# Reordered short-convolution stage, start-up and hybrid-mixer operands in a two-block decoder kernel

### What does this kernel compute?

```python
def _short_conv_mixer(x, w_in, conv_w, w_out):
    b_gate, c_gate, h = jnp.split(x @ w_in, 3, axis=-1)
    return (b_gate * _causal_dwconv(c_gate * h, conv_w)) @ w_out

def first_block(x, ...):                       # i = 0: short conv, i = 1: latent attention
    for i in range(DEPTH):
        m, j = i % N_MIXERS, i // N_MIXERS
        if m == 0:
            y = _short_conv_mixer(x, sc_w_in[j], sc_conv_w[j], sc_w_out[j])
        elif m == 1:
            y = _mla_mixer(x, mla_w_dq[j], mla_g_q[j], ...)
...
        x = _layer_norm(ALPHA * x + y, ln_mix_g[i], ln_mix_b[i])
        x = _layer_norm(ALPHA * x + _sq_relu_mlp(x, ff_w1[i], ff_w2[i]), ln_ff_g[i], ln_ff_b[i])

def second_block(x, ...):
    for i in range(DEPTH_2):
        x = x + 0.5 * swiglu(rms_norm(x, ffn1_norm[i]), ...)
        x = x + hybrid_mixer(x, mix_norm[i], w_in[i], ...)
        x = x + 0.5 * swiglu(rms_norm(x, ffn2_norm[i]), ...)
    return rms_norm(x, final_norm)

# hybrid_mixer: z, xbc, dt, q, k, v = split(rms_norm(x) @ w_in)
#   xbc = silu(causal_depthwise_conv(xbc)); y = rms_norm(ssd_chunked(xbc, dt) * silu(z))
#   att = chunked_rel_attention(q, k, v); return concat([y, att]) @ w_out
```

### What was edited?

Short convolution: the product of chunk c with `sc_w_out` comes two chunks later instead of one, so the slabs stand in another order (loads, roundings, remainders and products alike), and the ten multiplications of zeros ahead of chunk 1 are gone. Start: the first slab is loaded, rounded and split by output columns (the first 128, then the rest) instead of by rows, and the first three slabs are multiplied high x high, high x low, low x high, each part waiting only for its own operand. ScalarE copies the transposed convolution weights out of their bank before it rounds slab 4. GpSimd loads the first layer norm's rows once slab 3 has been used. Latent attention: the first query product waits for two of the three groups of latent operands, and the second output product moves from head step 7 to 8. Hybrid mixer: the rows of tile 0 are turned ahead of `keys_queries(1)`, without a wait for the decays, and those of tile 1 after it; the normed scan outputs are turned half by half, and their first product waits for two of the four groups.

```diff
@@ -105,6 +105,7 @@
     S_SC = 0
+    DOWN = [S_SC + n for n in (9, 13, 14, 15)]
     S_FF = [S_SC + N_SC, S_SC + N_SC + N_FF + N_MLA]
@@ -285,6 +286,10 @@
+        def columns(a, f):
+            return a[:, 0, :].rearrange("p (k n) -> p k n", k=KD)[:, :, f * P:(f + 1) * P]
@@ -336,20 +341,19 @@
             m = S_SC
-            for c in range(SC_CHUNKS + 1):
+            for c in range(SC_CHUNKS + 2):
                 for part in range(3 if c < SC_CHUNKS else 0):
...
                     f0 = part * D + c * CHUNK_F
-                    k0 = 0
+                    n0 = 0
                     if m == 0:
-                        k0 = KD // 2
-                        sp.dma_start(raw3(m, KD, CHUNK_F)[:, 0:k0, :], w_in[:, 0:k0, f0:f0 + CHUNK_F])\
-                            .then_inc(first_landed, 16)
-                    load(m, raw3(m, KD, CHUNK_F)[:, k0:, :], w_in[:, k0:, f0:f0 + CHUNK_F])
+                        n0 = P
+                        sp.dma_start(raw3(m, KD, CHUNK_F)[:, :, 0:n0], w_in[:, :, f0:f0 + n0]).then_inc(first_landed, 16)
+                    load(m, raw3(m, KD, CHUNK_F)[:, :, n0:], w_in[:, :, f0 + n0:f0 + CHUNK_F])
                     m += 1
-                if c:
+                if c >= 2:
                     place_free(m)
-                    load(m, raw3(m, CT, D), w_out[:, c - 1, :, :])
+                    load(m, raw3(m, CT, D), w_out[:, c - 2, :, :])
                     m += 1
@@ -510,6 +514,7 @@
+            pool.wait_ge(slab_used, 4)
             norm_rows(1, (gain[:, :], t["ln_mix_g"][0], D), (bias[:, :], t["ln_mix_b"][0], D))
@@ -670,14 +675,18 @@
             act.wait_ge(first_landed, 16)
-            copy(weight_hi[:, 0, 0:SLAB // 2], raw[:, 0, 0:SLAB // 2]).then_inc(first_hi, 1)
+            copy(columns(weight_hi, 0), columns(raw, 0)).then_inc(first_hi, 1)
             act.wait_ge(landed[0], landed_at[0])
-            copy(weight_hi[:, 0, SLAB // 2:], raw[:, 0, SLAB // 2:]).then_inc(hi_done, 1)
+            copy(columns(weight_hi, 1), columns(raw, 1)).then_inc(hi_done, 1)
             for m in range(1, RING):
...
             m = S_SC
-            for c in range(SC_CHUNKS + 1):
+            for c in range(SC_CHUNKS):
+                if c == 0:
+                    act.wait_ge(cols_turned, 1)
+                    copy(cols[:, :], up[3][:, 0:ROWS]).then_inc(cols_ready, 1)
+                    act.wait_ge(cols_ready, 1)
                 if c < SC_CHUNKS:
@@ -688,10 +697,6 @@
                     round_slab(m + 1 + RING)
-                    if c == 0:
-                        act.wait_ge(cols_turned, 1)
-                        copy(cols[:, :], up[3][:, 0:ROWS]).then_inc(cols_ready, 1)
-                        act.wait_ge(cols_ready, 1)
                     act.wait_ge(sc["ch_made"], c + 1)
@@ -700,15 +705,19 @@
                             .then_inc(sc["conv0"], 1)
+                    if c >= 2:
+                        round_slab(m + 2 + RING)
+                        act.wait_ge(slab_used, DOWN[c - 2] + 1)
                     act.wait_ge(sc["y_made"], c + 1)
...
                          tmp_d[:, :].rearrange("p (f n) -> p f n", f=CT)).then_inc(sc["y_hi"], 1)
-                    round_slab(m + 2 + RING)
+                    if c < 2:
+                        round_slab(m + 2 + RING)
                     m += 3
-                if 0 < c < SC_CHUNKS:
-                    if c < SC_CHUNKS - 1:
-                        round_slab(m + RING)
+                if c == 2:
+                    round_slab(m + RING)
                     m += 1
+            round_slab(m + RING)
@@ -990,10 +999,14 @@
             keys_queries(0)
-            for g in range(4):
-                act.wait_ge(hy["xs_ps"], g + 1)
-                copy(y_tok[:, g // 2, g % 2 * HALF:(g % 2 + 1) * HALF], acc[:, g, :]).then_inc(hy["xs_out"], 1)
+            def rows_out(tile):
+                for h in range(2):
+                    act.wait_ge(hy["xs_ps"], 2 * tile + h + 1)
+                    copy(y_tok[:, tile, h * HALF:(h + 1) * HALF], acc[:, 2 * tile + h, :]).then_inc(hy["xs_out"], 1)
+            rows_out(0)
             keys_queries(1)
+            rows_out(1)
             for g in range(SSD_GROUPS):
@@ -1035,7 +1048,7 @@
                 act.wait_ge(hy["y_ps_t"], g + 1)
-                copy(xh[:, 4 * (g % 2):4 * (g % 2) + 4, (g // 2) * P:(g // 2 + 1) * P],
+                copy(xh[:, 4 * (g // 2):4 * (g // 2) + 4, (g % 2) * P:(g % 2 + 1) * P],
                      up[g][:, :].rearrange("p (k n) -> p k n", k=4)).then_inc(hy["y_hi"], 1)
@@ -1150,9 +1163,9 @@
             dve.wait_ge(first_hi, 1)
-            rest(weight_lo[:, 0, 0:SLAB // 2], raw[:, 0, 0:SLAB // 2], weight_hi[:, 0, 0:SLAB // 2]).then_inc(first_lo, 1)
+            rest(columns(weight_lo, 0), columns(raw, 0), columns(weight_hi, 0)).then_inc(first_lo, 1)
             dve.wait_ge(hi_done, 1)
-            rest(weight_lo[:, 0, SLAB // 2:], raw[:, 0, SLAB // 2:], weight_hi[:, 0, SLAB // 2:]).then_inc(lo_done, 1)
+            rest(columns(weight_lo, 1), columns(raw, 1), columns(weight_hi, 1)).then_inc(lo_done, 1)
             for m in range(1, RING):
@@ -1177,15 +1190,18 @@
                 vec.tensor_tensor(tmp_d[:, :], b_bank[:, :], tmp_c[:, :], ALU.mult).then_inc(sc["y_made"], 1)
+                if c >= 2:
+                    split_slab(m + 2 + RING)
                 dve.wait_ge(sc["y_hi"], c + 1)
...
                      hh[:, CT * (c % 2):CT * (c % 2) + CT, :]).then_inc(sc["chunk"], 1)
-                split_slab(m + 2 + RING)
+                if c < 2:
+                    split_slab(m + 2 + RING)
                 m += 3
-                if c:
-                    if c < SC_CHUNKS - 1:
-                        split_slab(m + RING)
+                if c == 2:
+                    split_slab(m + RING)
                     m += 1
+            split_slab(m + RING)
             layer_norm(1, S_SC + N_SC - 1, 32, "tok")
@@ -1469,18 +1485,21 @@
-            for g in range(4):
-                tile, h = g // 2, g % 2
-                dve.wait_ge(hy["xs_out"], g + 1)
-                hd = tile * SSD_HEADS + 8 * h
-                vec.tensor_tensor(heads(xdt[:, tile, h * HALF:(h + 1) * HALF]), heads(acc[:, g, :]),
-                                  per_head(dt[:, hd:hd + 8]), ALU.mult).then_inc(hy["xdt"], 1)
-                if g == 1:
-                    dve.wait_ge(hy["decays"], 1)
-                    dve.wait_ge(hy["xdt"], 2)
-                    vec.tensor_tensor(heads(xdt_end, SSD_HEADS), heads(xdt[:, 0, :], SSD_HEADS),
-                                      per_head(dt_work[:, 7, 0:SSD_HEADS], SSD_HEADS), ALU.mult).then_inc(hy["cb"], 1)
+            def dt_rows(tile):
+                for h in range(2):
+                    g = 2 * tile + h
+                    dve.wait_ge(hy["xs_out"], g + 1)
+                    hd = tile * SSD_HEADS + 8 * h
+                    vec.tensor_tensor(heads(xdt[:, tile, h * HALF:(h + 1) * HALF]), heads(acc[:, g, :]),
+                                      per_head(dt[:, hd:hd + 8]), ALU.mult).then_inc(hy["xdt"], 1)
+            dt_rows(0)
+            dve.wait_ge(hy["decays"], 1)
+            dve.wait_ge(hy["xdt"], 2)
+            vec.tensor_tensor(heads(xdt_end, SSD_HEADS), heads(xdt[:, 0, :], SSD_HEADS),
+                              per_head(dt_work[:, 7, 0:SSD_HEADS], SSD_HEADS), ALU.mult).then_inc(hy["cb"], 1)
             split_slab(HQK + 1 + RING)
+            dt_rows(1)
@@ -1540,15 +1559,15 @@
             split_slab(HZ + 3 + RING)
-            for tile in range(TILES):
-                y = y_tok[:, tile, :]
-                dve.wait_ge(hy["rstd"], tile + 1)
-                for c in HALVES:
+            for c in HALVES:
+                for tile in range(TILES):
+                    y = y_tok[:, tile, :]
+                    dve.wait_ge(hy["rstd"], tile + 1)
                     vec.scalar_tensor_tensor(y[:, c], y[:, c], rstd[:, tile:tile + 1], gain2[:, c], ALU.mult, ALU.mult)\
...
             for g in range(4):
-                tile, f = g // 2, g % 2
+                tile, f = g % 2, g // 2
                 dve.wait_ge(hy["y_hi"], g + 1)
@@ -1584,28 +1603,38 @@
-            def up_product(m, bank, b=None):
+            def up_product(m, bank):
+                for f in range(CT):
+                    ins = up_block(bank[:, f * TOKENS:(f + 1) * TOKENS], m, f * P, CHUNK_F, KD)
+                ins.then_inc(slab_used, 1)
+            def first_product(m, bank):
...
                     dst = bank[:, f * TOKENS:(f + 1) * TOKENS]
-                    if b is None:
-                        ins = up_block(dst, m, f * P, CHUNK_F, KD)
-                        continue
                     w_h, w_l = [[w[:, m % RING, k * CHUNK_F + f * P:k * CHUNK_F + f * P + P] for k in range(KD)]
                                 for w in (weight_hi, weight_lo)]
+                    if m == 0 and f == 0:
+                        pe.wait_ge(operand_high, 4)
+                        pe.wait_ge(operand_low, 1)
```

(88 more changed lines are left out.)

### What did one profiled run look like?

One profiled execution on the slowest core, in us unless ns is written; L12 is line 12 of the kernel. 1 busy time (PEld: TensorE's weight loads), 2 busy tenths in 40 slices (PEclk: granted clock), 3 DMA queues, 4 the chain that ended last, 5 costly groups with the idle time before them and its releaser, 6 DMA issues.

```text
span 1121.6 us, 15439 instructions
## 1 busy us (share of the span) xinstructions
PE 1086.0 (97%) x6164; PEld 945.4 (84%) x6166; DVE 694.3 (62%) x771; ACT 541.7 (48%) x631; POOL 55.1 (5%) x105
## 2 busy tenths in 40 slices
PE   8998999999999999999989999999989999999997
PEld 7997888888988788888868888889988778888886
DVE  4666755565775766565666555546966766655552
ACT  4543544444366354444355444445646736444442
POOL 1000000000200100000010000000040110000000
PEclk9999999999999999999989999999999999999999
DMA  9745655655572475666636565555664164655531
GB/s 330 253 163 176 220 192 187 192 188 165 140 241 62 169 242 188 196 194 197 190 114 226 188 192 185 181 155 174 188 211 144 58 191 165 225 188 187 187 113 37
DMA packets 139233, 201.71 MB, mean 180 GB/s; under 512 B 9144, under 2 KB 114848, under 8 KB 139184
## 3 DMA queue, kind: packets, MB, share of 16 engines
q1 hardware_dynamic: 135872, 190.20, 53.0%
q0 software_dynamic: 3312, 10.83, 3.0%
HBM read 199.95 MB, written 1.06 MB: 179 GB/s over the span
## 4 chain that ended last, share of the span: by engine, by line
PE 88%; DVE 7%; ACT 3%; issue 1%; POOL 1%; DVEq 0%; POOLq 0%; ACTq 0%
PE up L1621 22%; PE up L1624 12%; PE acc L1632 11%; PE acc L1633 11%; PE acc L1635 11%; PE up L1582 3%; PE up L1584 3%; PE up L1583 3%; PE acc L1744 2%; DVE weight_lo L1063 2%; PE acc L1752 2%; PE acc L1745 2%; PE up L1687 1%; ACT weight_hi L604 1%; DVE tmp_b L1454 1%
## 5 line engine op out<-in xcount | busy, mean ns | idle before, releaser
L1063 DVE TENSOR_TENSOR weight_lo<-raw,weight_hi 128x2048 fp32r<-128x2048 f32 (+4 forms) x184 | 410.4, 2236 | 141.4 <-ACT weight_hi L604 141.3
L604 ACT ACTIVATE weight_hi<-raw 128x2048 fp32r<-128x2048 f32 (+4 forms) x184 | 342.7, 1869 | 147.5 <-PE acc L1635 132.0
L1621 PE MATMUL up<-x_parts,weight_hi 128*128 128x512 f32 x1088 | 271.5, 391 | 0.0
L1621 PEld LDWEIGHTS up<-x_parts,weight_hi 128*128 128x128 f32 x1088 | 198.5, 188 | 37.5
L1632 PE MATMUL acc<-weight_hi,hh 128*128 128x512 f32 x480 | 187.6, 391 | 3.0 <-DVE hl L1063 3.0
L1633 PE MATMUL acc<-weight_lo,hh 128*128 128x512 f32 x480 | 187.4, 391 | 0.0
L1624 PEld LDWEIGHTS up<-x_parts,weight_lo 128*128 128x128 f32 x1088 | 148.4, 190 | 10.6
L1624 PE MATMUL up<-x_parts,weight_lo 128*128 128x256 f32 x1088 | 151.7, 282 | 0.0
L1635 PE MATMUL acc<-weight_hi,hl 128*128 128x512 f32 x480 | 151.2, 389 | 0.0
L1582 PE MATMUL up<-x_parts,weight_hi 128*128 128x256 f32 x396 | 113.7, 287 | 1.1 <-ACT arena L604 0.6
L1583 PE MATMUL up<-x_parts,weight_hi 128*128 128x256 f32 x396 | 112.0, 283 | 0.0
(11 more groups left out here) (244 smaller groups left out, 1056.7 us busy)
## 6 DMA issues: line engine op xcount, KB each, us to landing
raw<-in_ff_w SPq DMA_DIRECT2D x64, 1024.0 KB, 5.5
raw<-in_ffn_w_down SPq DMA_DIRECT2D x22, 1024.0 KB, 4.8
raw<-in_ffn_w_gate SPq DMA_DIRECT2D x20, 1024.0 KB, 5.3
raw<-in_ffn_w_up SPq DMA_DIRECT2D x20, 1024.0 KB, 5.3
raw<-in_w_in SPq DMA_DIRECT2D x14, 1024.0 KB, 5.8
raw<-in_sc_w_in SPq DMA_DIRECT2D x11, 1024.0 KB, 8.8
raw<-in_w_out SPq DMA_DIRECT2D x6, 1024.0 KB, 4.9
raw<-in_sc_w_out SPq DMA_DIRECT2D x4, 1024.0 KB, 5.6
```

The costliest lines, as they stand in the source:

```text
L604: return nc.scalar.activation(dst, src, ACT.Copy, **kw)
L1063: return vec.tensor_tensor(dst, whole, high.bitcast(F32), ALU.subtract)
L1621: mm(bank.rearrange("p (a n) -> p a n", a=2), w_h[k], x_parts[:, k, :, :], start=k == 0, stop=k == KD - 1, skip_group_check=True)
```

### What were the times without the change?

| | us |
|---|---|
| median of 3 runs (lowest, highest) | 1123.33 (1123.1, 1123.95) |
| the profiled execution's own time | 1123.4 |
| span of its trace | 1121.6 |
| TensorE busy in the span | 1086.0 (97%) |
| VectorE busy | 694.3 (62%) |
| ScalarE busy | 541.7 (48%) |
| GpSimd busy | 55.1 (5%) |

### What was expected?

TensorE, busy for 97% of the span, bounds the kernel. 6.3 us through the short convolution and about 8 us in hybrid mixer and attentions make about 14 us; less 1.5 us gives 1110.8 us, range 1107.0 to 1115.5.

### Did it help?

Change in run time: -1.2%.

The changed kernel took 1111.84 us (median of 4; 1111.57 to 1112.06) against 1123.64 us for the kernel before on the same chip (1123.1 to 1127.73): 11.8 us less. The medians alone give a ratio of 0.9895; the recorded ratio is 0.9884 with a 95% interval of 0.9867 to 0.99, so the gain is clear of the noise. The time lies in the forecast range, 1.0 us above the forecast 1110.8 us. The profiled execution took 1111.94 us, its span is 1110.1 us, 11.5 us shorter.

What follows compares the result with a forecast made beforehand.

Steps and rivals of the forecast that it cites:

- The start: Kernel start: with high x high first, TensorE needs only the rounding, not the remainder, and starts about 1.2 us sooner.
- The ten multiplications of zeros: Ahead of chunk 1: they do no useful work and chunk 1's weights are ready, so 2.1 us come off in full.
- The wait for the low part of the short convolution's last chunk: End of the short convolution: an output product of about 5.4 us now lies ahead and covers the 3.0 us wait.
- The hybrid mixer's transposes: Tile 0's transposes and the key/query product fill the 4.0 us wait for exponentials; some 1.6 us more return from the clock.
- reserve of 1.5 us: Taken off the sum for gains that come up against ScalarE or VectorE in the attention steps: 1.5 us.
- The scan outputs half by half: Hybrid mixer: the half-by-half order of the scan outputs takes out about 1.3 us.
- The smaller waits in the two attentions: Both attentions: smaller waits of TensorE come off, perhaps 1 us.
- The way to a slower kernel: First chunks: shorter first-load pieces land late, ScalarE leaves the ring late, TensorE stalls; about 1127 us, chance of slower 0.03.

### Why was the prediction right?

The forecast was 12.5 us less than the 1123.33 us of the kernel before, in a range of 1107.0 to 1115.5 us; 11.8 us were measured. The main cause is the first 101 us, the start and the short convolution, where TensorE lost two waits, a stretch at the lower clock and ten multiplications of zeros: the first layer norm's first turned tile comes 8.1 us sooner in the trace, of 11.5 us at the end. With these parts alone changed, the latent attention and the hybrid mixer being left as before, the kernel took 1115.51 us against 1126.12 us.

- **The start, forecast at 1.2 us.** TensorE starts behind ScalarE's rounding at 9.70 us instead of behind VectorE's remainder at 11.21 us, 1.5 us sooner (in the five other traces with the new start at 9.41 to 10.05 us). Beside that the granted clock was 1.00 (2.4 GHz) from 11 to 14 us where it had been 0.50 (1.2 GHz), and that gave another 1.35 us (the second slab's product starts 2.86 us sooner in all). The forecast left the clock out here. With the old start put back the span was 2.4 us longer. Not all of it can be counted on: with the same new start and an idle time of 1.9 us, another execution ran at 0.50 from 11 to 14 us. The slabs behind it hardly took it back: the second slab's product began at 15.69 us with its high part, ahead of that slab's remainder, which was done at 17.54 us, and lost some 0.2 us at the part that needs it.
- **The ten multiplications of zeros, forecast at 2.1 us.** Put back, they delayed the first turned tile by 2.17 us, counted from the first product. The term was right.
- **The wait for the low part of the short convolution's last chunk, forecast at 3.0 us.** It is gone from the trace. The output product of chunk 1, 24 multiplications, now stands in front, and VectorE's low part of the last chunk (91.20 to 91.89 us) is done 1 us before TensorE asks for it (92.88 us), though ScalarE rounds that chunk only once that product is over. With the products put back to one chunk behind, the wait of 3.01 us was back, but the kernel took 1117.0 us, and the trace shows some 6 us at the lower clock behind the wait; the first turned tile was 5.8 us late. In the profiled execution of the kernel before the clock had stayed up. The term was right for that trace and too small for an execution whose clock falls behind the wait.
- **The hybrid mixer's transposes, forecast at 4.0 us of wait and 1.6 us of clock.** At the transposes this came true: with them the lead grew by 5.7 us. But 4.0 us of it were given back at once, and this is the step that was wrong. The forecast had the wait filled and, but for a reserve of 1.5 us, nothing new behind it. In the trace TensorE came to the product that needs VectorE's masked products 2.1 us before they were done (820.26 us), and behind this wait the clock fell to 0.50 up to 824 us, where four multiplications took 3.27 us of the chain instead of 1.72 us. The masked products still hung on the same exponentials by another way: ScalarE rounds the next slab only behind them, and from that slab's remainder at 809.93 us VectorE worked for 10.3 us almost without a break, with the remainder of one more slab between the two tiles' rows. In the kernel before, VectorE had been ready 1.3 us before TensorE. Net the early transposes bring 1.5 us in the traces: with them put back together the span was 1.6 us longer. Of the 4.0 us the wait is 2.1 us; the rest is the clock and can fail to come: with the zeros put back the same wait left it at 1.00. The reserve of 1.5 us that the forecast took off for such things was too small by some 2.5 us.
- **What stands behind that wait.** With VectorE's slab moved behind the masked products the 2.1 us and the lower clock went, and the last keys came 4.0 us sooner (5.0 us, of which 1.0 us was there before); but the kernel took 1111.6 us, no less. VectorE then waited 1.52 us for sums that GpSimd loads, TensorE 2.0 us for VectorE, and the clock was at 0.50 for 10 us, which cost the most: 3.9 us of a lead of 5.0 us. That the wait brought it isn't shown: with the zeros put back the clock was at 0.50 for some 7 us in the same place, behind waits of 0.45 and 0.75 us. Ahead of that load GpSimd has four multiplications and eight loads of the bias. That a kernel with this chain shortened would be faster wasn't tried.
- **The scan outputs half by half, forecast at 1.3 us.** The wait of 1.3 us is gone, and a second wait of 0.55 us for the normed outputs came; 0.7 us are left. **The smaller waits in the two attentions, forecast at 1 us,** brought 1.0 us between the first turned tile and the second block. In the hybrid mixer's attention TensorE's wait of 0.9 us for the keys went too, but brought nothing: the lead was 10.8 us at the copy of the last keys and 10.8 us at the last scan product.
- **The way to a slower kernel,** late slabs by the shorter pieces and by the rounding that ScalarE holds back, did not come. The first half slab's rounding began at 8.50 us instead of 8.86 us, and slab 4's remainder, needed from about 33 us, was done at 28.7 us.

In short the terms ahead of the first layer norm were right or too small, and the term of the hybrid mixer's transposes was too large by 4.0 us. That the total came out within 1.0 us is in part luck: the 1.65 us not counted at the start made up for most of the 2.5 us that the reserve missed.

### What carries over to other kernels?

Moving work in front of a wait moves the wait to the next thing that the other engines owe: before counting an idle time as won, follow each engine's own queue up to TensorE's next request, and look for slab work that stands ahead of a small result which TensorE needs. Putting each output product one chunk later pays at the end of the stage, where a whole product (24 multiplications, 5.4 us) then covers the last chunk's wait, here with 1 us to spare. A wait of TensorE should be counted with its clock: here 3 us of idle time cost 3.0 us in one execution and 5.8 us in another, and 2.1 us of idle time cost 4.0 us in one and 2.1 us in another.

### What did the runs show of the hardware?

- **The clock behind a short idle time differs from trace to trace.** Ahead of the first product TensorE was idle for 1.8 to 2.2 us in six traces with the new start; in five of them the granted clock stayed at 1.00, in one it was 0.50 from 11 to 14 us. Both traces with the old start, idle for 3.03 us, have the 0.50. In these three traces TensorE fell idle at 8.1 to 8.2 us and began again at 10.05 us or later; in the other five it fell idle at 7.5 to 7.7 us and began again by 9.70 us. Which of this decides about the clock isn't shown. Idle for 3.01 us ahead of the last chunk's product, it kept the clock once and lost it once. The wait of 2.1 us in the hybrid mixer lost it in three traces and kept it in one, the one with the zeros back, which then ran at 0.50 from 841 to 847.7 us behind waits of less than 0.8 us. Executions of one kernel differ too: with VectorE's slab moved one took 1110.64 us at a mean granted clock of 0.994 and another 1114.81 us at 0.990. The Trainium skill ("TensorE: Matmul & The Clock Gate", section "What's actually happening") states that the number of cold multiplications at a kernel's start varies between runs of one kernel. The traces and times here agree with that as far as they go.
- **A remainder of a slab took 3.13 us beside two of GpSimd's multiplications.** VectorE forms such a remainder in 2.29 us elsewhere, and at 816.07 us with the slab moved it took 2.27 us. The long one, at 815.13 us in the changed kernel, ran entirely beside GpSimd's third and fourth multiplications of 128x512. The fourth took 3.09 us, where the fourth took 1.04 us in the kernel before; all four took 8.76 us instead of 6.71 us. VectorE's timeline and GpSimd's in the changed kernel, then GpSimd's in the kernel before:

```profile
809.93 2.29 DVE L1076 TENSOR_TENSOR weight_lo<-raw,weight_hi 128x2048 fp32r<-128x2048 f32 x1 [2.37 <-ACT weight_hi L609]
815.13 3.13 DVE L1076 TENSOR_TENSOR weight_lo<-raw,weight_hi 128x2048 fp32r<-128x2048 f32 x1
```

```profile
810.40 8.76 POOL L566 TENSOR_TENSOR normed<-normed,arena 128x512 f32<-128x512 f32 x4 [6.52 <-ACT normed L609]
```

```profile
819.46 6.71 POOL L561 TENSOR_TENSOR normed<-normed,arena 128x512 f32<-128x512 f32 x4 [6.51 <-ACT normed L604]
```

  The Trainium skill ("GPSIMD Engine Reference", section "1. Specifications") says that GpSimd shares its SBUF interfaces with VectorE and contends with VectorE's instructions that have two SBUF inputs. The remainder is one, and the trace agrees: 0.84 us longer for it, some 2 us for GpSimd. The 3.13 us stand in all four traces in which this remainder falls beside these two multiplications. But it isn't always VectorE that loses: the remainder at 809.93 us ran beside GpSimd's first multiplication and took its usual 2.29 us, while that multiplication took 2.73 us. The 0.84 us are part of the 2.1 us that TensorE waits.
